# The recurrent mixer's input: turned before its root at the end of the dense layer, the root applied to the outputs

**Profile.** One profiled execution on the slowest core, in us unless ns is written; L12 is line 12 of the kernel. 1 busy time (PEld: TensorE's weight loads), 2 busy tenths in 40 slices (PEclk: granted clock), 3 DMA queues, 4 the chain that ended last, 5 costly groups with the idle time before them and its releaser, 6 DMA issues. The chain is left out here.

```text
span 2588.7 us, 40001 instructions
## 1 busy us (share of the span) xinstructions
PE 2425.3 (94%) x15188; PEld 2029.9 (78%) x15188; DVE 1804.0 (70%) x2443; ACT 1424.3 (55%) x1898; POOL 317.6 (12%) x214
## 2 busy tenths in 40 slices
PE   7779899989897999989998997999999999999998
PEld 6447579989885899757997986788888888888887
DVE  3665555567575555574556765998898898888986
ACT  4242244345552544243435542777878777877776
POOL 4110200014442000000003430000000000000000
PEclk9899899999899999979999998999999999999999
DMA  7510325544231454414545404899999999999995
GB/s 259 177 41 27 130 98 195 181 151 142 98 131 66 147 178 163 166 66 147 195 162 175 152 2 160 319 373 391 364 394 372 387 375 377 382 377 384 372 382 212
DMA packets 180011, 573.86 MB, mean 222 GB/s; under 512 B 11966, under 2 KB 81726, under 8 KB 136764
## 3 DMA queue, kind: packets, MB, share of 16 engines
q1 hardware_dynamic: 175932, 558.27, 58.1%
q0 software_dynamic: 2992, 11.01, 1.7%
q10 hardware_dynamic: 976, 3.03, 0.3%
HBM read 564.16 MB, written 6.29 MB: 220 GB/s over the span
## 5 line engine op out<-in xcount | busy, mean ns | idle before, releaser
L3498 DVE TENSOR_TENSOR moe_weights_low<-ring,moe_weights_high 128x1024 fp32r<-128x1024 f32 x672 | 780.1, 1219 | 93.7 <-ACT moe_weights_high L3747 93.7
L3747 ACT CAST moe_weights_high<-ring 128x1024 fp32r<-128x1024 f32 x672 | 687.1, 1053 | 107.1 <-PE banks L258 104.3
L256 PE MATMUL banks<-moe_weights_high,moe_rows_high 128*128 128x512 f32 x896 | 354.6, 396 | 3.1 <-DVE moe_rows_low L3503 2.5
L258 PE MATMUL banks<-moe_weights_low,moe_rows_high 128*128 128x512 f32 x896 | 350.2, 391 | 0.0
L257 PE MATMUL banks<-moe_weights_high,moe_rows_low 128*128 128x512 f32 x896 | 349.5, 390 | 0.0
L256 PE MATMUL banks<-ffn_x_high,ffn_weights_high 128*128 128x256 f32 x1056 | 299.0, 283 | 0.7 <-DVE ffn_x_low L3110 0.7
L257 PE MATMUL banks<-ffn_x_high,ring_low 128*128 128x256 f32 x1056 | 297.5, 282 | 0.0
L258 PE MATMUL banks<-ffn_x_low,ffn_weights_high 128*128 128x256 f32 x1056 | 297.4, 282 | 0.0
L3291 DVE TENSOR_TENSOR ring_low<-ring,ffn_weights_high 128x2048 fp32r<-128x2048 f32 x60 | 134.8, 2289 | 125.2 <-ACT ffn_weights_high L3260 125.2
L256 PEld LDWEIGHTS banks<-ffn_x_high,ffn_weights_high 128*128 128x128 f32 x1056 | 199.0, 188 | 4.2 <-DVE ffn_x_low L3110 1.3
L257 PEld LDWEIGHTS banks<-ffn_x_high,ring_low 128*128 128x128 f32 x1056 | 199.4, 189 | 2.6
(11 more groups left out here) (636 smaller groups left out, 4607.8 us busy)
## 6 DMA issues: line engine op xcount, KB each, us to landing
ring<-in_moe_gate_pieces SPq DMA_DIRECT2D x112, 1024.0 KB, 6.9
ring<-in_moe_up_pieces SPq DMA_DIRECT2D x112, 1024.0 KB, 7.2
ring<-in_moe_down_pieces SPq DMA_DIRECT2D x112, 1024.0 KB, 7.1
ring<-in_ffn_w SPq DMA_DIRECT2D x66, 1024.0 KB, 7.8
ring<-in_od_w_in SPq DMA_DIRECT2D x10, 2048.0 KB, 8.0
ring<-in_o_w_in SPq DMA_DIRECT2D x8, 2048.0 KB, 8.8
ring<-in_e_ffn_w_gate SPq DMA_DIRECT2D x11, 1024.0 KB, 5.4
ring<-in_e_ffn_w_up SPq DMA_DIRECT2D x11, 1024.0 KB, 8.0
```

The source lines that it names most:

```text
L256: pe.matmul(out_, lh, rh, start=start, stop=False)
L258: return pe.matmul(out_, lh, rl, start=False, stop=stop)
L3498: dve.tensor_tensor(lo[:, b], piece, hi[:, b].bitcast(F32), ALU.subtract).then_inc(sems["lo_done"], 1)
L3747: act.copy(hi[:, b * 1024:(b + 1) * 1024], piece).then_inc(sems["hi_done"], 1)
```

**Starting point.**

- time, median of 3 runs: 2591.49 us (2590.56 to 2592.35)
- span of the profiled execution: 2588.7 us
- PE busy: 2425.3 us (94%)
- DVE busy: 1804.0 us (70%)
- ACT busy: 1424.3 us (55%)
- POOL busy: 317.6 us (12%)

**Computes.**

```python
hn = rms_norm_2(h, ln_mix[layer])          # h * rsqrt(mean(h^2) + eps) * gain
h = h + gated_deltanet(hn, o_w_in[j], o_conv_w[j], ...)
# gated_deltanet: hn @ w_in (1024 x 4112): q, k, v (3 x 1024 columns, a causal
# convolution over 4 tokens, then silu), the gate (1024 columns, silu),
# and 2 x 8 columns for the decay and beta
```

**Patch.** The dense layer's last two steps are ordered by bank instead of by step. Once the first half of the columns of both token tiles has been added, `h` is turned as it is; only the gain is applied. The root of each token is found beside that and applied to the outputs: to each of the 24 tiles as a row (`root_row`), to the 16 columns and the gate as a column. The weights of the 16 columns have a place of their own in the arena, the ring's fourth slot takes the first tiles' weights, and both are cast ahead of the additions. The first halves of two tile products stand between the two halves of the 16 columns' product.

```diff
+        def mixer_front(gain, w_few, n, few_piece):
...
+            def few_parts():
+                piece_turn[0] = few_piece
+                high, at, take_rest = split_piece(raw, low, (P, KD, n), (landed, 16))
+                return low, high, at, take_rest
...
+            def turn_half(half):
+                for k0 in range(half * 4, half * 4 + 4, 2):
+                    bank = banks[k0 // 2]
+
+                    @block.tensor
+                    def _(pe):
+                        for due in unseen(pe, bank.free, [added[t, half] for t in range(TT)]):
+                            pe.wait_ge(*due)
+                        for k in (k0, k0 + 1):
+                            for t in range(TT):
+                                at = (k - k0) * T + t * P
+                                last = pe.transpose(bank.ap[:, at:at + P], h[:, t, k * P:(k + 1) * P], ident)
+                        last.then_inc(*M.tick())
...
+                            act.activation(x_high[:, k, :], part(k), ACT.Identity, scale=g[:, k:k + 1]).then_inc(*S.tick())
...
+        def last_step(following, entered, up_done, down_done, product_done, steps, add, last_products):
+
+            x = following()
+            added = x["added"]
+            for b in banks[0:4]:
+                b.free = (product_done, steps)
+            slots[0].free, slots[2].free = (up_done, steps), (down_done, steps - 2)
+            for at in (0, 1, 4, 5):
+                piece_free[at] = (up_done, steps)
+            slot_turn[0] = 3
+            x["load"](entered)
+            x["begin"]()
+            for t, n in ((0, 0), (1, 0), (0, 1)):
+                last_products(t, n)
+                add(t, n)
+                banks[4 + 2 * t + n].free = added[t, n] = V.at()
+            x["square"](0, 0)
+            x["turn_half"](0)
+            last_products(1, 1)
+            slots[1].free = piece_free[2] = piece_free[3] = M.at()
+            add(1, 1)
+            banks[7].free = added[1, 1] = V.at()
+            x["square"](1, 0)
+            x["square"](0, 1)
+            x["first_products"]()
+            x["turn_half"](1)
+            x["square"](1, 1)
...
+                if following is not None:
+                    return
...
+            def last_products(t, n):
+                @block.tensor
+                def _(pe):
+                    for due in unseen(pe, (down_low, steps // 4 * 2 + 1), (hl_done, steps)):
+                        pe.wait_ge(*due)
+                    rows, cols = slice(t * P, (t + 1) * P), slice(n * 512, (n + 1) * 512)
+                    for j in range(2):
+                        last = passes(pe, acc[t * 2 + n].ap, (hh[j][:, rows], hl[j][:, rows]),
+                                      tuple(w[:, j, cols] for w in down_w[0]), start=False, stop=(j == 1))
+                    last.then_inc(*M.tick())
+                summed[t, n] = M.at()
...
+            def begin():
+                x["few"] = x["few_parts"]()
+                x["few_ready"] = x["few"][3]()
+                for i in range(2):
+                    split_one(i)
+                for i in range(2):
+                    parts_ready[i] = split[i][2]()
...
-            normed = norm_turned(h, D, None, x_parts, g_in, params_landed, early)
-            top[0] = keep
-            small_have = project_few(few[0], 2 * H, normed, gab[:, :, W:])
...
+                    tile_passes(pe, i, tile_bank[i], range(0, 4))
+                for due in unseen(pe, normed):
+                    pe.wait_ge(*due)
+                front["few_products"](pe, range(4, KD)).then_inc(*M.tick())
...
+                    tile_passes(pe, i, tile_bank[i], range(4, KD)).then_inc(*M.tick())
...
+                        dve.tensor_copy(root_row, bank2.ap[:, 0:T]).then_inc(*V.tick())
+                        for t in range(TT):
+                            dve.tensor_scalar(gab[:, t, W:], bank2.ap[:, T + t * 2 * H:T + (t + 1) * 2 * H],
+                                              root[:, t:t + 1], None, ALU.mult).then_inc(*V.tick())
...
+                    x = hat[i % 2]
+                    dve.tensor_tensor(x, bank.ap[:, 0:T], root_row, ALU.mult).then_inc(*V.tick())
+                    bank.free = V.at()
+                    dve.wait_ge(*V.at())
+                    dve.tensor_scalar(raw[b], x, taps[:, i, 3:4], None, ALU.mult).then_inc(*V.tick())
                     for back in (1, 2, 3):
                         dve.wait_ge(*V.at())
-                        dve.scalar_tensor_tensor(out=raw[b][:, back:T], in0=ps[:, 0:T - back],
+                        dve.scalar_tensor_tensor(out=raw[b][:, back:T], in0=x[:, 0:T - back],
                                                  scalar=taps[:, i, 3 - back:4 - back], in1=raw[b][:, back:T],
...
-                    act.activation(gab[:, t, c0:c0 + n], ps, ACT.Silu).then_inc(*S.tick())
+                    act.activation(gab[:, t, c0:c0 + n], ps, ACT.Silu, scale=root[:, t:t + 1]).then_inc(*S.tick())
...
-            "ffn2": lambda: swiglu("ffn2", dense_src, F // 256),
+            "ffn2": lambda: swiglu("ffn2", dense_src, F // 256, deltanet_front),
```

More of the change, by code:

```diff
@@ L3129, in ffn_front, with load, _, square @@
                         begin=begin, add=add, square=square, turn_half=turn_half, take_between=take_between)
-        def swiglu(stage, src, n_pairs):
+        def mixer_front(gain, w_few, n, few_piece):
+            g = column_param(*gain)
+            at = ARENA - 2 * KD * T - UNIT - KD * n
+            raw = arena[:, at:at + KD * n].rearrange("p (k n) -> p k n", n=n)
+            low = nc.alloc_sbuf_tensor_at(f"{gain[0]}_{gain[1]}_few_low", [P, KD * n], F32R,
+                                          offset=arena_base + 4 * at)[:].rearrange("p (k n) -> p k n", n=n)
+            landed = new_semaphore(f"{gain[0]}_{gain[1]}_few_landed")
+            added, x_ready = {}, {}
+            def load(after):
+                @block.sync
+                def _(sp):
+                    for due in unseen(sp, after):
+                        sp.wait_ge(*due)
+                    sp.dma_start(raw, w_few.rearrange("(k p) n -> p k n", p=P), allow_slow_non_contiguous=True).then_inc(landed, 16)
+            def few_parts():
+                piece_turn[0] = few_piece
+                high, at, take_rest = split_piece(raw, low, (P, KD, n), (landed, 16))
+                return low, high, at, take_rest
+            def square(t, half):
+                @block.scalar
+                def _(act):
+                    for due in unseen(act, S.at(), added[t, half]):
+                        act.wait_ge(*due)
+                    act.activation(squares[:], h[:, t, half * 512:(half + 1) * 512], ACT.Square, scale=D ** -0.5,
+                                   accum_out=h_sums[:, t, half:half + 1]).then_inc(*S.tick())
+            def turn_half(half):
[10 more added lines that the diff above has]
+                        last.then_inc(*M.tick())
+                    turned = M.at()
+                    part = lambda k: bank.ap[:, (k - k0) * T:(k - k0 + 1) * T]
+                    @block.scalar
+                    def _(act):
+                        for due in unseen(act, params_landed):
+                            act.wait_ge(*due)
+                        act.wait_ge(*turned)
+                        for k in (k0, k0 + 1):
+                            act.activation(x_high[:, k, :], part(k), ACT.Identity, scale=g[:, k:k + 1]).then_inc(*S.tick())
+                    rounded = S.at()
+                    @block.vector
+                    def _(dve):
+                        for due in unseen(dve, params_landed):
+                            dve.wait_ge(*due)
+                        dve.wait_ge(*rounded)
+                        for k in (k0, k0 + 1):
+                            dve.scalar_tensor_tensor(out=x_low[:, k, :], in0=part(k), scalar=g[:, k:k + 1],
+                                                     in1=x_high[:, k, :].bitcast(F32), op0=ALU.mult,
+                                                     op1=ALU.subtract).then_inc(*V.tick())
+                    bank.free = V.at()
+                x_ready[half] = V.at()
+            return dict(load=load, few_parts=few_parts, added=added, square=square, turn_half=turn_half, x_ready=x_ready)
@@ L3132, in swiglu @@
+        def swiglu(stage, src, n_pairs, following=None):
             front = fronts[stage]
+            entered = [lane.at() for lane in (V, S, M, G) if lane.count]
             xh, xl, x_ready, up_landed, up_high, up_low = (
@@ L3186, in _ @@
                 run(body, sp)
-            summed = []
+            summed = {}
             @block.tensor
@@ L3248, in _ @@
                                tuple(w[:, 1, cols] for w in down_w[0]), start=False, stop=True).then_inc(*M.tick())
-                        summed.append(M.at())
+                        summed[t, n] = M.at()
[9 more added lines that the diff above has]
+                    last.then_inc(*M.tick())
+                summed[t, n] = M.at()
```

(157 more changed lines are left out.)

**Predicted.** TensorE was taken as the bound on both sides of a 17 us gap; 9 us gained there, less 1.5 to 2 us for VectorE's added product, made 7 us: 2584.5 us predicted, range 2579 to 2590.

**After the run.** The edit cost 0.62% of the run time.

The changed kernel took 2611.39 us (median of 4 runs, 2606.53 to 2614.34), the kernel before 2591.92 us on the same chip (4 runs, 2590.56 to 2593.44): a ratio of 1.0062, 95% interval 1.0048 to 1.0076. It is 19.5 us slower, where 7 us less had been forecast (2584.5 us).

A forecast was written before the change was run, and what follows sets the result against it.

The forecast's parts named there:

- the handover: Dense layer's end to mixer's first tiles: turning the unscaled residual early fills a 17 us gap; gain 9 us, about 2 clock.
- the two long waits: TensorE's waits in that gap: 3.92 us for the residual's sums, root and scalings, 4.86 for turned halves; 2 to 3 stay.
- So it fits, but closely: Mixer's 24 tiles: the root product adds 10 us to VectorE, about 64 of 70 us busy; 1.5 to 2 us given back.
- The way named for the other side: Mixer's tiles: convolution steps reading SBUF slow beside GpSimd's splits, VectorE bounds, 12 us back, about 2594 us; no separate chance.
- the 72 later steps: The convolution's steps over the mixer's tiles, counted in the prediction as 72 of 482 ns each.

**Why the prediction was wrong.**

**Main cause.** The convolution's input moved from PSUM to SBUF, and there its first steps wait until a running GpSimd split (the subtraction that takes the low part of a weight piece, 2.4 us) is over. Over the 24 tiles the first step took 0.989 us on average instead of 0.354 undisturbed, the second 0.744 instead of 0.483: 21.5 us of waiting, which made VectorE busy 95.6 of 104.9 us and took the lead from TensorE. With only the place of the product changed, to PSUM, the kernel took 2593.47 us, level with the kernel before on the same chip (2593.56), where the changed kernel had been 19.5 us above it on another, and no step was longer than 0.49 us. With the product in SBUF and GpSimd's splits taken away instead, the first step took 0.354 us each time and the kernel 2596.23 us. Counted in the traces from the dense layer's last split to the experts' first load, the handover gives 6.2 us, the product takes 5.8, and its place in SBUF takes 15.6: 15.2 us more in sum.

**The handover, the dense layer's end with the turned residual: right.** The forecast was 9 us, with the second tile product ending at 1387 or 1388 instead of 1397. Counted from the dense layer's last split, its last matmul starts 9.5 us earlier (29.0 and 19.5 us after that split) and the first convolution 8.1 us; TensorE's clock is 1.00 where it was 0.74, and the two long waits of 3.92 and 4.86 us fell to 0.97 and 0.80. With the product left out the kernel took 2586.24 us, 7.3 us under the kernel before (6.2 in the traces). So most of this gain reaches the end.

**"So it fits, but closely", with 1.5 to 2 us given back: the step that failed.** The step put the price of the product with the root on VectorE at 1.5 to 2 us. It added the product's 412 ns, 24 times, to VectorE's busy time and left the other operations at their old durations. The product was sized well (10.1 us). Two things were not. First, the durations of the operations behind it belonged to operands in PSUM: in the new place the first step alone would be faster (0.354 against 0.481 us) but beside a GpSimd split it took up to 2.53. These waits sum to 21.5 us on VectorE and cost the kernel 15.6 us between the traces with the product in SBUF and in PSUM. Second, even in PSUM the product costs 7.2 us (2593.47 against 2586.24 without it; 5.8 between the traces), not 1.5 to 2. Averaged over the stretch VectorE has room, and in the middle, with the product in PSUM, the forecast holds (62.33 us busy, 64 forecast, TensorE at 68.93 of 70). But at the beginning of the tiles, where VectorE has the spread root, the pieces' low parts and the first convolutions at once, TensorE waited 2.9 us for a root that hangs on VectorE's sums (2.0 without the product), and at the last tiles 3.1 us for the convolution's end (2.3 without). The granted clock of those slices was 0.83 and 0.89, against 0.91 and 1.00 without the product. How the 7.2 us divide between the waits and the clock the runs don't tell.

**The way named for the other side was the one that came, underpriced.** The prediction named it as its other outcome: the convolution's steps slow down beside GpSimd's splits, VectorE becomes the bound, 12 us are given back and the time is 2594 us. That VectorE becomes the bound through these splits is what the traces show, but product and waits gave back 21.4 us (5.8 and 15.6). The price went by the 72 later steps; in fact each meeting is a wait to the end of the split, up to 2.2 us at a time, and 9 of the 12 hit the step before them, the multiplication by one tap, which the price left out. A slower kernel was given a chance of only 0.05, though the trace of before held the sign: the splits of 128x1024 on VectorE, both operands in SBUF, took 1.22 us as a rule and up to 2.59 us in this stretch beside a GpSimd split, while the convolution's steps out of PSUM took 0.48 us beside the same splits. VectorE and GpSimd, before:

```profile
1393.42 2.59 DVE L594 TENSOR_TENSOR ring_low<-ring,pieces_high 128x1024 fp32r<-128x1024 f32 x1 [1.35 <-ACT pieces_high L586]
1395.94 0.47 DVE L4157 TENSOR_SCALAR arena<-banks,small_tensors 128x256 f32<-128x256 f32 x1
```

```profile
1392.52 5.76 POOL L600 TENSOR_TENSOR ring_low<-ring,pieces_high 128x1024 fp32r<-128x1024 f32 x2 [10.47 <-ACT pieces_high L586]
```

The Trainium skill, "SBUF — State Buffer", section "Who interferes with whom", has the rule: VectorE and GpSimd share one pair of SBUF ports as an exclusive lock, and whoever comes second stands still until the other's instruction is over; VectorE takes the shared pair in its two-port modes (a multiplication by a scalar can be one) or with two SBUF inputs against a GpSimd instruction that reads SBUF, and an operation with at most one SBUF input outside those modes does not meet GpSimd. This case's traces agree: 2.18 us for a first step of 0.354, with the split over 0.16 us ahead of its end; second steps of 0.483, with two SBUF inputs, took up to 2.71; and with the product in PSUM all 96 steps took 0.479 to 0.486 us while GpSimd did the same splits. No trace names the mode in which a step ran; that the first step was in a two-port mode is inferred from its 0.354 us, against 0.484 out of PSUM.

**What to carry to other kernels.**

An operation's duration belongs to the memories that its operands lie in: when a change puts an intermediate result into SBUF that was read from PSUM, look at what GpSimd runs at that time, and add the waits up by instruction, not by shares. Half a PSUM bank that is held anyway can be the better place for such a result. Where VectorE gets new work, look for room at the ends of the stretch, where the engines start and drain, and not only at its mean.

**What was not expected of the hardware.**

- The multiplication by a per-partition scalar, 128x256 in float32, took 0.354 us with its tensor in SBUF and 0.484 us with it in PSUM; the three-operand steps took 0.48 us in both places.
- The meeting of VectorE and GpSimd is no rare event here: 12 of 13 splits held up a convolution step. The product itself (one operand in PSUM) never waited, 0.415 to 0.425 us in all 24 tiles; a split that starts during it catches the operation after it, as at 1426.62.
